# Decay logits of a gated linear attention layer as one product of rounded parts and remainders

### Which function is being tuned?

```python
low = jnp.einsum('btd,zdr->zbtr', h, w_a1)                       # 1024 -> 2 x 16
logits = jnp.einsum('zbtr,zrk->zbtk', low, w_a2) + b_a[:, None, None, :]   # 16 -> 512
log_decay = jax.nn.log_sigmoid(logits.astype(jnp.float32)) / GLA_GATE_NORM
```

### What was edited?

`w_a1` stands three times in its slab, so that the same product gives three copies of `low` in 96 rows. ScalarE rounds all 96 to FP32R; VectorE replaces rows 32 to 63 by the remainder. The second weights are loaded three times too, rounded by ScalarE, and VectorE replaces rows 64 to 95 by their remainder. Each logit tile is then one FP32R product over 96 rows. VectorE signals `clipped` after it has read the bank; TensorE waits for that in place of `ld_done`. ScalarE gives the bank of `low` back after VectorE's subtraction.

```diff
-                    pe.wait_ge(sem["a2_in"], 16)
+                    pe.wait_ge(sem["a2_done"], 1)
...
                 if j >= 2:
-                    pe.wait_ge(sem["ld_done"], j - 1)
+                    pe.wait_ge(sem["clipped"], j - 1)
                 for a, b in HALVES:
-                    last = pe.matmul(pm[2 + j % 2][:, a:b], a2[0:2 * GLA_RANK, z, h * P:(h + 1) * P],
-                                     low[0:2 * GLA_RANK, a:b], start=True, stop=True)
+                    last = pe.matmul(pm[2 + j % 2][:, a:b], a2_parts[0:3 * LOW_ROWS, z, h * P:(h + 1) * P],
+                                     low_parts[0:3 * LOW_ROWS, a:b], start=True, stop=True)
...
                     if (g, j, t) == (0, 0, 4):
-                        pe.wait_ge(sem["ld_done"], 2 * GLA_HEADS - 1)
+                        pe.wait_ge(sem["clipped"], 2 * GLA_HEADS - 1)
                     if (g, j, t) == (1, 0, 0):
-                        pe.wait_ge(sem["ld_done"], 2 * GLA_HEADS)
+                        pe.wait_ge(sem["clipped"], 2 * GLA_HEADS)
...
             def take_low(s, i, u, src):
-                act.activation(tile_for(low[0:2 * GLA_RANK, :]), bank_of(src[0:2 * GLA_RANK, :]), ACT.Copy).then_inc(sem["psum_free"], 1)
-                act.wait_ge(sem["psum_free"], s + 1)
-                act.sem_inc(sem["low_done"], 1)
+                act.activation(tile_for(low_parts[0:3 * LOW_ROWS, :]), bank_of(src[0:3 * LOW_ROWS, :]), ACT.Copy).then_inc(
+                    sem["low_rounded"], 1)
+                act.wait_ge(sem["low_done"], 1)
+                act.sem_inc(sem["psum_free"], 1)
+
+            act.wait_ge(sem["a2_in"], 16)
+            act.activation(a2_parts[0:3 * LOW_ROWS, :, :], a2[0:3 * LOW_ROWS, :, :], ACT.Copy).then_inc(sem["a2_rounded"], 1)
...
-                order.mark(dve.tensor_scalar(clipped[:, :], pm[2 + j % 2][:, 0:TOK], col("b_a", j), 0.0, ALU.add, ALU.min))
-                order.wait()
+                dve.tensor_scalar(clipped[:, :], pm[2 + j % 2][:, 0:TOK], col("b_a", j), 0.0, ALU.add, ALU.min).then_inc(
+                    sem["clipped"], 1)
+                dve.wait_ge(sem["clipped"], j + 1)
...
-            step(S_GLA, 0, 0)
+            dve.wait_ge(sem["a2_rounded"], 1)
+            hi_lo = slice(2 * LOW_ROWS, 3 * LOW_ROWS)
+            dve.tensor_tensor(a2_parts[hi_lo, :, :], a2[hi_lo, :, :], a2_parts[hi_lo, :, :].bitcast(FP32), ALU.subtract).then_inc(
+                sem["a2_done"], 1)
+
+            def lower_low(s, i, u, src):
+
+                rows = slice(LOW_ROWS, 2 * LOW_ROWS)
+                dve.wait_ge(sem["low_rounded"], 1)
+                dve.tensor_tensor(tile_for(low_parts[rows, :]), bank_of(src[rows, :]), tile_for(low_parts[rows, :]).bitcast(FP32),
+                                  ALU.subtract).then_inc(sem["low_done"], 1)
+
+            step(S_GLA, 0, 0, lower_low, first=True)
```

More of the change, by code:

```diff
@@ L28 @@
 GLA_RANK = 16
+LOW_ROWS = 2 * GLA_RANK
 GLA_CHUNK = 128
@@ L181, in trunk @@
         [gla_v, cum], _ = scratch(hid_at, ("gla_v", [TOK // P, 8 * P]), ("cum", [2, GLA_HEADS, TOK]))
-        [a2, restart], _ = scratch(ada_at, ("a2", [2, GLA_HEADS * P]), ("restart", [TOK]))
+        [a2, restart], at = scratch(ada_at, ("a2", [2, GLA_HEADS * P]), ("restart", [TOK]))
+        [a2_parts], _ = scratch(at, ("a2_parts", [2, GLA_HEADS * P]), dtype=FP32R)
         [gla_g], _ = scratch(ada_at, ("gla_g", [KT, LAT]))
@@ L185, in trunk @@
         [soft], _ = scratch(gla_at, ("soft", [2, TOK]))
-        [clipped, low], _ = scratch(cond_rep_at, ("clipped", [TOK]), ("low", [TOK]))
+        [clipped], at = scratch(cond_rep_at, ("clipped", [TOK]))
+        [low_parts], _ = scratch(at, ("low_parts", [TOK]), dtype=FP32R)
         [k_out], k_out_end = scratch(cond_rep_at, ("k_out", [TOK]))
@@ L220, in trunk @@
                  "stat_done", "h_ready", "mod_f", "x_hi_done", "centred", "std_done", "lin_done", "silu_done",
-                 "acc_free", "hid_split", "a2_in", "level_in", "level_done", "low_done", "logit_done",
+                 "acc_free", "hid_split", "a2_in", "level_in", "level_done", "low_done", "low_rounded", "a2_rounded", "a2_done", "clipped", "logit_done",
                  "abs_done", "log_done", "ld_done", "step_raw", "step_exp", "folded", "k_grown", "q_grown", "k_merged", "keys_set", "q_set", "q_kept", "gram_done",
@@ L465, in _ @@
             sp.wait_ge(sem["ada_taken"], ADA_TILES)
-            sp.dma_start(a2[0:2 * GLA_RANK, :, :], a2_in).then_inc(sem["a2_in"], 16)
+            sp.dma_start(a2[0:3 * LOW_ROWS, :, :], a2_in).then_inc(sem["a2_in"], 16)
             with sp.Fori(23, S_GLA_OUT // 4) as i:
@@ L2178, in _slabs @@
     got = [cut(attn_w_in[0], n) for n in ATTN_COLS[:12]] + values(value_cols) + [cut(attn_w_out[0], n) for n in range(KT)] + ffn(0)
-    rank = np.concatenate([gla_w_a1[0, 0], gla_w_a1[0, 1]], axis=1)
+    rank = np.concatenate([gla_w_a1[0, 0], gla_w_a1[0, 1]] * 3, axis=1)
     got += [cut(rank, 0)] + [cut(gla_w_in[0], n) for n in (*range(4, 8), *range(0, 4))]
@@ L2230, in _arrays @@
         a2[z * GLA_RANK:(z + 1) * GLA_RANK, z] = gla_w_a2[0, z]
+    a2 = np.concatenate([a2] * 3)
     slabs, gates = _slabs(attn_w_in, attn_w_out, gla_w_in, gla_w_a1, gla_w_out, ffn_w_up, ffn_w_down)
```

### What does the profiler show before the change?

One profiled execution on the slowest core, in us unless ns is written; L12 is line 12 of the kernel. 1 busy time (PEld: TensorE's weight loads), 2 busy tenths in 40 slices (PEclk: granted clock), 3 DMA queues, 4 the chain that ended last, 5 costly groups with the idle time before them and its releaser, 6 DMA issues.

```text
span 1693.9 us, 23398 instructions
## 1 busy us (share of the span) xinstructions
PE 1637.3 (97%) x8712; PEld 1459.5 (86%) x8712; DVE 1114.1 (66%) x1796; ACT 706.0 (42%) x1096; POOL 97.8 (6%) x81
## 2 busy tenths in 40 slices
PE   8999999998999999999999899999989999999997
PEld 7998877898999999999999886877767788888885
DVE  6678766486888568875776656167775664564566
ACT  4212565336333223322334655255544543343345
POOL 0200000122000000000001300010002100000002
PEclk9999999999999999999999999999999999999999
DMA  9344100031334433443322112100123233333322
GB/s 366 126 142 150 63 1 1 26 137 38 136 113 137 135 124 100 149 137 112 130 69 81 47 50 66 57 26 26 38 64 98 75 99 92 95 99 100 99 87 75
DMA packets 37281, 159.52 MB, mean 94 GB/s; under 512 B 4145, under 2 KB 4401, under 8 KB 31057
## 3 DMA queue, kind: packets, MB, share of 16 engines
q1 hardware_dynamic: 37202, 158.44, 28.6%
HBM read 156.33 MB, written 2.10 MB: 94 GB/s over the span
## 4 chain that ended last, share of the span: by engine, by line
PE 88%; DVE 5%; ACT 4%; issue 2%; DMA 1%; POOL 0%; SPq 0%; ACTq 0%; DVEq 0%
PE pm L536 54%; PE pm L518 5%; PE pm L776 4%; PE pm L864 3%; PE pm L958 3%; PE pm L705 3%; PE pm L556 2%; PE pm L731 2%; PE pm L684 2%; PE pm L911 2%; PE pm L718 1%; ACT mod_t L1038 1%; PE pm L894 1%; DMA ada_w<-first_ada 1%; DVE h_res L1746 1%
## 5 line engine op out<-in xcount | busy, mean ns | idle before, releaser
L1470 DVE TENSOR_TENSOR w_lo<-raw,w_hi 128x1024 fp32r<-128x1024 f32 x185 | 231.0, 1250 | 337.6 <-ACT w_hi L1019 293.3
L1019 ACT ACTIVATE w_hi<-raw 128x1024 fp32r<-128x1024 f32 x171 | 181.3, 1060 | 548.5 <-PE pm L536 464.7
L536 PE MATMUL pm<-x_hi,w_hi 128*128 128x384 f32 (+1 forms) x1272 | 373.6, 351 | 0.0
L536 PE MATMUL pm<-x_hi,w_lo 128*128 128x384 f32 (+1 forms) x1272 | 372.6, 351 | 0.0
L536 PE MATMUL pm<-x_lo,w_hi 128*128 128x384 f32 (+1 forms) x1272 | 372.5, 350 | 0.0
L536 PEld LDWEIGHTS pm<-x_hi,w_hi 128*128 128x128 f32 x1272 | 232.7, 188 | 15.2 <-DVE w_lo L1470 1.2
L536 PEld LDWEIGHTS pm<-x_lo,w_hi 128*128 128x128 f32 x1272 | 233.1, 188 | 14.1
L536 PEld LDWEIGHTS pm<-x_hi,w_lo 128*128 128x128 f32 x1272 | 233.0, 188 | 14.2
L1496 DVE CUSTOM_DVE_ANT_0 ada_w<-ada_w,cond_rep 128x1024 f32<-128x1024 f32 x80 | 102.6, 1283 | 0.0
L2083 POOL TENSOR_TENSOR sum<-sum,sq_t 128x768 f32<-128x768 f32 (+1 forms) x28 | 46.8, 1671 | 936.7 <-ACT sq_t L1157 936.7
L536 PE MATMUL pm<-hid_hi,w_hi 128*128 128x384 f32 (+1 forms) x330 | 98.7, 353 | 0.2 <-DVE w_lo L1470 0.2
(11 more groups left out here) (255 smaller groups left out, 2765.4 us busy)
## 6 DMA issues: line engine op xcount, KB each, us to landing
raw<-slabs SPq DMA_DIRECT2D x185, 512.0 KB, 3.7
ada_w<-ada SPq DMA_DIRECT2D x44, 1024.0 KB, 4.9
ada_w<-first_ada SPq DMA_DIRECT2D x4, 1024.0 KB, 18.1
raw<-gates SPq DMA_DIRECT2D x8, 512.0 KB, 3.6
h_res<-x SPq DMA_DIRECT2D x4, 768.0 KB, 16.1
out<-h_res SPq DMA_DIRECT2D x8, 256.0 KB, 2.0
rope<-rope SPq DMA_DIRECT2D x1, 512.0 KB, 23.2
level_f<-level SPq DMA_DIRECT2D x1, 448.0 KB, 4.4
```

The source lines that it names most:

```text
L536: last = pe.matmul(out_p[:, at:at + b - a], w[slot][:, ks], x[:, k, a:b], start=(k == 0 and w is w_hi and x is hi), stop=(k == tiles - 1 a ...
L1019: act.activation(w_hi[nxt % 2][:, :], raw[nxt % 4][:, :], ACT.Copy).then_inc(sem["split_hi"], 1)
L1470: dve.tensor_tensor(w_lo[nxt % 2][:, :], raw[nxt % 4][:, :], w_hi[nxt % 2][:, :].bitcast(FP32), ALU.subtract).then_inc(sem["split_lo"], 1)
```

### What were the times without the change?

| What | Value |
|---|---|
| Time, median of 3 runs | 1698.97 us (1695.83 to 1699.62) |
| The profiled execution's own time | 1695.69 us |
| Its span | 1693.9 us |
| TensorE (PE) busy | 1637.3 us, 97% of the span |
| VectorE (DVE) busy | 1114.1 us, 66% |
| ScalarE (ACT) busy | 706.0 us, 42% |
| Chain that ended last | PE 88%, DVE 5%, ACT 4% |

### What happened to the run time?

The edit hardly moved the run time (-0.38%).

The changed kernel takes 1691.85 us (median of 12 runs, 1689.34 to 1693.62), the kernel before 1697.59 us (median of 12, 1694.18 to 1701.71): 5.7 us less. The ratio is 0.9962, 95% interval [0.9953, 0.9971], so 4.9 to 8.0 us at these times. The profiled execution has a span of 1688.1 us against 1693.9 us. Its first keys and queries already come 1.0 us earlier than in the trace before, ahead of the changed work; in the six traces of this study that place lies up to 4.6 us apart, among kernels with the same change too. So positions are compared as distances inside the stage, not as times of the span.

A forecast was written before the change was run, and what follows sets the result against it. The prediction took TensorE, nearly always busy, and a chain of logits, softplus, scan and slab remainders to bound the stage. Gains of 3.1 and 2.2 us, about 5.4 us in sum, gave 1693.5 us, range 1689.5 to 1697.5.

The forecast's parts named there:

- The price of the product: Logit pairs in the gated layer's key and query projections: 2.79 to about 0.7 us, 8.4 us less over four pairs.
- What the new handshake costs: Before the first pair: the low product's remainder adds about 1.0 us on VectorE and holds ScalarE too.
- The rounding of the second weights and their remainder: Preparation of the second weights: claimed to fall into idle time of both ScalarE and VectorE.
- Up to the third pair: Stage up to the third logit pair: 2.1 us saved twice, less about 1.1 us, giving 3.1 us.
- From the third pair to the second value slab: Softplus, decay and remainder chain shortened only at late logits: about 0.4 and 1.8 us, together 2.2 us.
- The sum: Whole stage: about 5.4 us gained, which the matmul-bound rest should keep.
- the wait of 2.6 us at the eighth tile: TensorE's wait for the finished decay, ending at 1036.32: moves behind the clipping, worth up to 2.6 us more.
- The way to end slower: Delayed first softplus and TensorE's new waits at lowered clock outweigh the saving: near 1703 us; chance of slower 0.04.

### Why was the prediction right, and where it was not?

**The main cause.** The logits became cheap on TensorE. With the shorter product alone, the banks still given back behind the finished decay, the kernel took 1690.92 us against 1697.34 us, 6.4 us less; with the earlier return alone 1.6 us less, an amount that its interval does not tell from nothing. Both together took 5.7 us less than before, so no gain of the return on top of the shorter product shows.

**The price of the product.** It was forecast that a pair of logit tiles would fall from 2.8 to about 0.7 us, 2.1 us for each of four pairs. The chain of waits after the change shows 0.70 us for the second pair, where it showed 2.77 us; the first pair, which starts from a wait, took 0.96 us. The same columns cost a quarter, with 96 rows in place of 32. The Trainium skill, "FP8 and Floating Point Precision", section "TensorE Precision Notes", says that true FP32 goes through the array in four passes; 2.77 to 0.70 us agrees.

**What the new handshake costs.** About 1.0 us was set aside for VectorE's remainder of the low product, and it took 0.95 us, ahead of the first pair. TensorE waited 0.7 us for it, and the first softplus started 0.8 us later than before, 5.2 against 4.4 us after the last remainder's products ahead of the stage. ScalarE waited 1.2 us before it rounded the next slab; TensorE had no further wait until behind the third pair. The rounding of the second weights and their remainder, 1.0 us on ScalarE and 2.0 us on VectorE, were over at 977.64 us, before ScalarE began to copy the low product at 978.24 us, as forecast.

**Up to the third pair.** Forecast: 3.1 us less by then. From the last remainder's products ahead of the stage (977.62 us before, 976.61 us after) to the slabs behind the second pair (1002.76 and 998.39 us), the stretch went from 25.14 to 21.78 us: 3.4 us. This term held.

**From the third pair to the second value slab.** Forecast: 2.2 us, set by the chain of softplus, decays and slab remainders on VectorE. That chain did move so: counted from the third pair's turn, the end of the slab ahead of it, the remainder that lets the second value slab start was ready after 36.0 us before (1018.34 to 1054.37 us) and after 33.7 us with the change (1012.24 to 1045.95 us), 2.3 us sooner. Of these, 0.6 us came up to the end of the sixth decay and 1.7 us behind it, where 0.4 and 1.8 us had been forecast. But this term was mis-sized at the end, for TensorE came later than the remainder. It had waited 4.4 us for the slab before, ran that slab at the lower clock (mean granted clock 0.67 against 0.79, 8.3 against 6.9 us), and ended the first value slab only at 1047.37 us, where ScalarE's next rounding had waited for it: 35.1 us after the third pair's turn, where before the change the second value slab started after 36.1 us. Of 2.2 us, 1.0 us was left: the forecast let the remainder alone decide and gave nothing to TensorE's own wait and lower clock ahead of it.

**The sum.** 5.4 us were forecast, 3.1 and 2.2 rounded. In the two traces the stage gives 3.4 and 1.0 us, 0.4 us in the second value slab, which no longer starts from a wait (8.1 against 8.5 us), and 1.7 us from a fall of the clock that only the trace of before has there: 6.4 us. Those 1.7 us come back later in the span, so 4.7 us are the stage's own gain between these two executions. The two spans differ by 5.8 us, since 1.0 us more lies ahead of the stage, where the changed work has not begun; the medians say 5.7 us, with 4.9 to 8.0 us in the interval. So it is in part luck that the forecast of 5.4 us lies this close: one term was more than 1 us too large, and what makes up the difference between 4.7 and 5.7 us is not shown. The forecast time, 1693.5 us, was counted from three runs of the kernel before with a median of 1698.97 us; twelve runs gave 1697.59 us, and the measured time lies 1.65 us below the forecast.

**The rest of the spared time.** Four cheaper pairs and the wait of 2.6 us at the eighth tile were worth 11 us on TensorE by the rows of before, and half of that arrived. The forecast said that TensorE would be seen waiting for slab remainders, and it waits 6.0 us for two of them. That VectorE's order holds part of it was shown by moving two remainders ahead of the decays, that of the last query slab, for which TensorE had waited 4.4 us, and that of the second value slab: 1688.71 us, 3.1 us less than the change alone, in the stage 4.1 us less. Moving only the first of the two gained nothing, 1693.57 us, 1.7 us more by the medians: the second value slab now waited 2.2 us for its remainder and then took 10.0 in place of 8.1 us, at a mean granted clock of 0.84.

**The way to end slower.** It was named as new waits whose lowered clock would cost more than the product saves. The cost is real, 1.4 us at one slab, but the net gain is still 5.7 us.

### What carries over to other kernels?

When one engine's work in a shared stage is made cheaper, follow the other engines' program order to the next thing that the first engine needs: here the remainders behind the decays held back a good part of 11 us. Giving a bank back earlier is worth little where the next instruction waits for the same engine anyway: with the earlier return alone the list of waits shows 2.5 us at the slab in place of 2.6 us at the tile, and the median fell by 1.6 us, which its interval does not tell from nothing. A wait that is only moved can even cost more than it did: with one remainder moved, TensorE waited 2.0 us in the first value slab and 2.2 us ahead of the second, the mean granted clock in the stretch behind each was 0.78 and 0.84, and the stage took 1.4 us longer. Not every such wait was followed by a fall: with both remainders moved the one of 2.0 us was not, at 1.00.

### What did the runs show of the hardware?

The remainder of the second weights, 32 rows of 1,024 elements, took 2.00 us on VectorE, where 128 rows of as many took 1.22 us in the same stage:

```profile
975.64 2.00 DVE L1868 TENSOR_TENSOR a_parts<-a,a_parts 32x1024 fp32r<-32x1024 f32 x1 [0.73 <-ACT a_parts L1235]
```

GpSimd's last subtraction ran from 974.74 to 976.56 us, so it covers the first 0.92 us of this. Without that overlap the instruction would take 1.08 us, an estimate from these times. The Trainium skill, "SBUF — State Buffer", section "Who interferes with whom", says that a VectorE instruction with two SBUF inputs contends with a GpSimd instruction that reads SBUF, over a shared port pair that is locked for one of them. The 2.00 us agree with that but do not show it: in all four traces with this instruction the overlap is 0.9 us, and no run took the GpSimd instruction away.

A stretch of lower clock kept about its size from trace to trace but not its place: at 1003 us in the trace of before, where it cost 1.7 us, and between 1240 and 1250 us in the other five. The plain product does not explain it, since with that product and the earlier return the clock stayed at 1.00 from 1003 to 1007 us. What sets the place stays open.
